# A new order of jobs for one decoder layer on eight cores: the projections, the backward recurrences and the four mixers

**Trace summary.** The page is one execution under the profiler, slowest core; times in us unless marked ns, Lnnn a source line. Parts: engine busy times, 40 slices in busy tenths (PEclk is TensorE's granted clock), DMA queues, the critical chain, the costliest instruction groups (busy, mean ns, idle before and its releaser), DMA issues.

```text
span 659.2 us, 11370 instructions; the slowest of 8 cores (651.3 to 659.2 us)
## 1 busy us (share of the span) xinstructions
PE 603.2 (92%) x4844; PEld 553.8 (84%) x4844; DVE 275.2 (42%) x590; ACT 186.6 (28%) x421; POOL 62.7 (10%) x93
## 2 busy tenths in 40 slices
PE   0996999999999989979999898999999889999995
PEld 0794998899998978978778886886878789999995
DVE  2858424565015145338735614755742541110003
ACT  1742010753335243431112233135344111110001
POOL 1006112000000110034310000001100000000000
PEclk9997899999999999998969877899999989999998
DMA  8505214134302020223000001030003799999600
GB/s 242 176 29 156 95 52 139 57 118 169 98 0 65 1 65 1 88 60 111 1 1 1 33 2 65 1 129 1 1 3 117 220 317 293 308 334 328 239 2 35
DMA packets 23570, 68.46 MB, mean 104 GB/s; under 512 B 3672, under 2 KB 5216, under 8 KB 21600
## 3 DMA queue, kind: packets, MB, share of 16 engines
q1 hardware_dynamic: 22944, 64.98, 30.1%
q0 software_dynamic: 288, 2.10, 1.1%
q10 hardware_dynamic: 288, 0.66, 0.4%
HBM read 66.10 MB, written 1.63 MB: 103 GB/s over the span
## 4 chain that ended last, share of the span: by engine, by line
PE 80%; DVE 10%; ACT 3%; DMA 3%; issue 2%; SPq 0%; POOL 0%; DVEq 0%; ACTq 0%
PE ps L2267 9%; PE ps L2253 8%; PE ps L621 8%; PE ps L623 7%; PE ps L622 7%; PE ps L1304 5%; PE ps L703 5%; PE ps L1330 4%; DMA buffer<-in_x 3%; PE ps L2042 2%; PE ps L1272 2%; PE ps L2242 1%; PE ps L732 1%; PE ps L1561 1%; PE ps L1804 1%
## 5 line engine op out<-in xcount | busy, mean ns | idle before, releaser
L621 PE MATMUL ps<-h_hi,w_in_split 128*128 128x344 f32 (+1 forms) x168 | 58.1, 346 | 17.8 <-DVE h_lo L540 17.3
L621 PE MATMUL ps<-w_in_split,h_hi 128*128 128x256 f32 (+1 forms) x224 | 68.0, 303 | 1.1 <-DVE w_in_split L616 1.1
L623 PE MATMUL ps<-w_in_split,h_lo 128*128 128x256 f32 (+1 forms) x224 | 66.0, 295 | 0.0
L622 PE MATMUL ps<-w_in_split,h_hi 128*128 128x256 f32 (+1 forms) x224 | 66.0, 295 | 0.0
L2267 PE MATMUL ps<-buffer 128*128 128x136 f32 x512 | 59.5, 279 | 0.0
L2267 PEld LDWEIGHTS ps<-buffer 128*128 128x128 f32 x512 | 59.4, 190 | 0.0
L622 PE MATMUL ps<-h_lo,w_in_split 128*128 128x344 f32 (+1 forms) x168 | 56.4, 336 | 0.0
L623 PE MATMUL ps<-h_hi,w_in_split 128*128 128x344 f32 (+1 forms) x168 | 56.1, 334 | 0.0
L2253 PE MATMUL ps<-buffer 128*128 128x136 f32 x448 | 52.3, 279 | 1.3 <-DVE buffer L2348 1.3
L2253 PEld LDWEIGHTS ps<-buffer 128*128 128x128 f32 x448 | 52.0, 190 | 1.5 <-DVE buffer L2348 1.5
L621 PEld LDWEIGHTS ps<-h_hi,w_in_split 128*128 128x128 f32 (+1 forms) x168 | 32.8, 195 | 21.2 <-issue 17.3
(11 more groups left out here) (297 smaller groups left out, 986.0 us busy)
## 6 DMA issues: line engine op xcount, KB each, us to landing
buffer<-in_w_up SPq DMA_DIRECT2D x8, 2048.0 KB, 28.7
buffer<-in_w_down SPq DMA_DIRECT2D x8, 2048.0 KB, 28.8
buffer<-in_w_in SPq DMA_DIRECT2D x9, 1024.0 KB, 6.8
buffer<-in_w_in SPq DMA_DIRECT2D x17, 512.0 KB, 6.8
buffer<-in_x SPq DMA_DIRECT2D x3, 1376.0 KB, 17.0
buffer<-in_w_out SPq DMA_DIRECT2D x4, 1024.0 KB, 5.2
buffer<-in_const_c SPq DMA_DIRECT2D x1, 1408.0 KB, 8.9
buffer<-in_x SPq DMA_DIRECT2D x1, 544.0 KB, 6.9
```

The lines of the kernel that those rows point to most:

```text
L621: pe.matmul(out, a_hi, b_hi, start=first, stop=False)
L622: pe.matmul(out, a_hi, b_lo, start=False, stop=False)
L623: return pe.matmul(out, a_lo, b_hi, start=False, stop=last)
```

**Old kernel.**

| what | value |
|---|---|
| median of 3 runs | 660.9 us (659.8 to 660.97) |
| the profiled execution's own time | 661.29 us |
| its span (slowest core; all cores 651.3 to 659.2) | 659.2 us |
| mean granted TensorE clock, that core | 0.945 |
| PE busy, share of the span | 603.2 us, 92% |
| DVE, ACT, POOL busy | 275.2, 186.6, 62.7 us |
| share of PE in the chain that ended last | 80% (DVE 10%, ACT 3%, DMA 3%, issue 2%) |
| a job T at full clock (starts of its successive products 0.16 us apart, 24 products) | 3.8 us |
| stage B / mixers / output and MLP | to 290 / 290 to about 520 / about 520 to 659 us |
| first front at the seam; second front | starts at 290.55, 1.16 us; at 298.05, 2.08 us |

**Computes.**

```python
h = _rms(x, P['norm_mix_pre'])
proj = jnp.einsum('btd,dc->btc', h, P['w_in'])
hq, hf, hi, hg, rw, sq, sk, sv, gq, gk, gv, ga, gg = _split(proj, IN_WIDTHS)
o_hg, hg_S = _hgrn2(hq, hf, hi, hg, lb, P['hg_norm'], hg_s0)
o_rw, rw_S, rw_shift = _rwkv7(rw, rw_shift0, rw_s0, ...)
o_sb = _sb_blocks(q_h, k_all, v_all, pos0, P['sb_bias']).reshape(B, T, GROUP_WIDTH)
o_gla, gla_S = _gla(gq, gk, gv, ga, gg, P['gla_a2'], P['gla_a_b'], P['gla_norm'], gla_s0)
mix = jnp.concatenate([o_hg, o_rw, o_sb, o_gla], axis=-1)
x = x + _rms(jnp.einsum('btc,cd->btd', mix, P['w_out']), P['norm_mix_post'])
u = jnp.square(jax.nn.relu(jnp.einsum('btd,df->btf', _rms(x, P['norm_ffn_pre']), P['w_up'])))
x = x + _rms(jnp.einsum('btf,fd->btd', u, P['w_down']), P['norm_ffn_post'])
```

**Patch.** The list of stage B: two of the three jobs `T` of `rv0` move ahead of the three `lw`; inside the backward recurrences the slots are filled with units that stood behind them (`gv` of the last two tiles, `sv` of the last), the GLA gates are computed inside recurrence 0, in a buffer of their own, and its `ga` products stand in two groups; the splits of `sv0` and `sv1` move to single `gv` jobs. At the seam: the preparation `la_s0` of the other mixers (VectorE) and the first wide query (GpSimd) go ahead of the wait for the whole of stage B, and so ahead of the presets. In stage C the first pair of tiles does both `front` jobs and then both `nat` jobs, and MERGED is another string of the same streams.

```diff
--- before.py
+++ after.py
@@ -146,19 +146,23 @@
...
             jobs.append(("suffix", x, i))
-        jobs.append(("la_gates",) if x else ("N", "hi", OWN - 2))
+        if x:
+            jobs.append(("la_gates",))
+        jobs.append(("N", "gv", OWN - 1) if x else ("N", "hi", OWN - 2))
         if x == 0:
...
             jobs.append(("suffix", x, i))
-            if i:
-                jobs.append(("N", name, i - 1))
+            if x == 0 and i == 1:
+                jobs.append(("gates", 1))
+            jobs.append(("N", name, i - 1) if i else ("N", "gv", OWN - 2) if x == 0 else ("N", "sv", OWN - 1))
             jobs.append(("state", x, i))
-            if x == 0 and 0 < i <= 3:
-                jobs.extend(("ga", 9 - 3 * i + j) for j in range(3))
-            if x == 0 and i == 1:
+            if x == 0 and i == 3:
+                jobs.extend(("ga", j) for j in range(5))
+            if x == 0 and i == 2:
+                jobs.extend(("ga", j) for j in range(5, NT + 1))
                 jobs.append(("gt",))
...
@@ -173,9 +177,10 @@
...
     jobs.append(("shift", "rk1"))
+    jobs.extend((("T", "rv0", 0), ("T", "rv0", 1)))
     jobs.extend(("lw", 0, g) for g in range(3))
     jobs.append(("scan", 0))
-    all_tokens("rv0")
+    jobs.append(("T", "rv0", 2))
     jobs.append(("rs_cols",))
...
@@ -219,14 +224,12 @@
...
     recurrence(0, "hi")
-    jobs.append(("gates", 1))
-    jobs.extend(("N", "gv", i) for i in (OWN - 1, OWN - 2))
     recurrence(1, "gv")
...
     turn("sv")
-    jobs.extend(("N", "sv", i) for i in range(OWN - 1, -1, -1))
+    jobs.extend(("N", "sv", i) for i in range(OWN - 2, -1, -1))
     return jobs
...
@@ -295,7 +298,9 @@
...
         fill()
-        if len(pair) == 2:
+        if len(pair) == 2 and p == 0:
+            rw[-1:] = [("front", pair[1]), ("nat", pair[0]), ("nat", pair[1])]
+        elif len(pair) == 2:
             rw.append(("front", pair[1]))
...
@@ -337,9 +342,9 @@
...
 
-MERGED = ("iiooiooiioiiooiiiiiiooiioiiiioiioioioiiiiciioiiocoiiociciioicooiiiiiiiociioioiiioiioiciioiioiiii"
-          "oiocoiiooioiciooiiccioiiiiciiiiiiicoiioiiocociocoiiiioicioiociioiiiioocoiioioooiiiociooiioioiioi"
-          "ioociiiiciiiiooiciioiiooiicoocicocoocpcpppcpcppp")
+MERGED = ("iiooiociiiiiiiiiiiiioioioiiioiioiioiioiioiicoiicoiiiooioiiioiiiiociiiiiiioiiooiicicioiociiociooc"
+          "iooioiioioiooiiooocicocoiocoioiiiociiciociiciiooiiiiiiioioiciiooiioiioioicooiiocoiooiocioiiiioii"
+          "ciioioiiiciiooiiiooiciiooiioiiicoocpcpcpcppcpcpp")
 STAGE_C = mixer_stage()
...
@@ -448,6 +453,7 @@
...
         assert KD * OWP <= 6 * GW
+        gate_tmp_gla = at(FREED + 2 * -(-RWP // ALIGN) * ALIGN, NT + 1, P)
         hiT, gvT = at(XS + 5 * (NT + 1) * P, 2, OW), at(FREED + -(-RWP // ALIGN) * ALIGN, 2, OW)
...
@@ -879,7 +885,7 @@
...
         SPLIT_AT = {"rk0": ("rv0",), "rk1": ("rv1",), "own_rr": ("sk0",), "own_rg": ("sk1",),
-                    "sk1": ("gk",), "own_hf": ("hf0",), "own_hq": ("hf1",), "gv0": ("sv0", "sv1")}
+                    "sk1": ("gk",), "own_hf": ("hf0",), "own_hq": ("hf1",)}
 
...
@@ -889,6 +895,9 @@
...
                             split_w_in(dve, UNITS.index(name))
+                for name, i in (("sv0", OWN - 3), ("sv1", OWN - 4)):
+                    if job == ("N", "gv", i):
+                        split_w_in(dve, UNITS.index(name))
                 if job == ("N", "hi", OWN - 3):
...
@@ -1000,7 +1009,7 @@
...
         def gate_tmp(x):
-            return gN if x == 0 else glN[:, 0]
+            return gN if x == 0 else gate_tmp_gla
 
...
@@ -2065,11 +2074,15 @@
...
             page_rows_vector(dve, step)
+            dve.wait_ge(S("la_state"), 2 * (NT + 1))
+            dve.wait_ge(S("la_prefix"), 1)
+            dve.wait_ge(S("const_c_in"), 16)
+            la_vector(dve, step, ("la_s0",))
             stage_b_over(dve)
...
             for item in STAGE_C:
-                if item[0] == "op":
+                if item[0] in ("op", "la_s0"):
                     continue
...
@@ -2085,12 +2098,14 @@
...
         def mixers_gpsimd(pool):
+            la_gpsimd(pool, LA_WIDE[0])
             stage_b_over(pool)
...
             for item in STAGE_C:
-                la_gpsimd(pool, item)
+                if item != LA_WIDE[0]:
+                    la_gpsimd(pool, item)
                 sb_gpsimd(pool, item)
...
```

**Estimate beforehand.** The prediction took TensorE, busy 92% of the span, as the bound, so only its idle time and half clock could be won. It summed 9 + 2 + 3 + 1 = 15 us, giving 646 us, between 637 and 656.

**Effect.** The kernel now needs 3.3% less time.

The changed kernel takes 639.2 us (median) against 660.45 us before (659.8 to 660.97). The ratio is 0.9669, with a 95% interval of 0.9645 to 0.9694: about 21.3 us less. The profiled run took 639.03 us, and the span of its slowest core is 636.9 us.

The account below looks back on a forecast made before the run.

Parts of the forecast that it names:

- The hole at the low-rank products: Before the low-rank products: two jobs T fill TensorE's 6.46 us wait for tanh and avoid half clock; about 11 us, counted 9.
- The discount: At the low-rank products: some of the 11 us may come back as a clock that falls later, so 9 counted.
- The backward recurrences: In the recurrences: more independent units between the 3.1 us of waits for VectorE should save 2 us.
- The seam between projections and mixers: At the seam: second front and earlier wide query end waits, 3 us, and 1 to 2 us of clock; 1 summed.
- the second front in the first wait: At the seam: the second front job fills the first 1.5 us wait of the nat products.
- The wait of 1.7 us for GpSimd, which the earlier wide query was to end: At the seam: the first wide scores wait 1.7 us; moving the wide query earlier ends the other wait there.
- The mixers' order: In the mixers: the new order moves equal work, counted 0 plus or minus 6 us; about 2 us per 4 at half clock.
- The feared opposite: In the mixers: thirteen inverse jobs leave TensorE waiting for evictions, clock falls more, 664 us; slower given chance 0.07.

**Why the prediction was right, and where a step of it failed.**

The forecast was 646 us, in 637 to 656, and 639.2 us were measured: the way was right, the gain was 21.3 us and not 15, and the time lies near the lower end of the range. The main cause is that TensorE, which bounds this kernel, lost both waits and stretches at 1.2 GHz: on the slowest core of each kernel it idles 39.0 us and not 56.0, and its 4,844 products keep it busy 597.9 us and not 603.2. It did so in two places: before the low-rank products of the decay (10.4 us in the median of the cores) and in the mixers (14.6 us in the median, and 9.8 us from the slowest core before to the slowest after).

**The hole at the low-rank products, counted at 9 us (11 by the rows, less 2 for a fall of the clock that might come later instead).** Right. TensorE had waited 6.46 us for ScalarE's tanh and then worked at a granted clock of 0.50. Two independent jobs of 3.8 us put into the hole leave no wait, and the clock stays at 1.00. With these two jobs put back alone the kernel took 648.8 us, 9.6 more, the wait came back with 6.45 us, and the part up to the next landmark took 10.2 us more. So 6.5 us are the wait and about 4 the clock. The Trainium skill says in "TensorE: Matmul & The Clock Gate", section "What's actually happening", that "the default state is throttled, and activity releases the throttle". This trace agrees: 0.50 behind the hole, 1.00 when it is filled. The discount wasn't needed.

**The backward recurrences, counted at 2 us.** Right in size: 81.2 to 79.7 us. VectorE's waits of 1.8 to 3.1 us went, but a new one of 2.1 us for ScalarE took part of it back. No run took this part of the change out alone; but the kernels with the old list of stage B all have 81.2 us here, and those with the new list 79.7, whatever the seam and the mixers' order.

**The seam between projections and mixers, counted at 3 us of waits and 1 of clock.** The size was too small, and its parts were put down to the wrong move. Three moves were made there: the other mixers' preparation on VectorE and GpSimd's first wide query ahead of the wait for all projections, and both fronts (the first products of RWKV) before both nats (its transposes). These three alone, in the kernel before, shortened the mixers by 7.9 us in the median (232.1 to 224.2), and taking them out of the changed kernel lengthened them by 5.9. On the average of the cores the waits are 2 us of this both times. Of the clock, 2.8 us are the half-speed stretch in the first 15 us behind the first front: the changed kernel has it on no core, and it is back on all eight when the moves are taken out. Alone, in the kernel before, the moves took away about half of it (2.6 to 1.2 us). What they brought beyond that lies in falls of the clock later in the mixers, at equal idle time, and can't be put down to them. And it wasn't the second front in the first wait that did it: with front, nat, front, nat put back alone the mixers took 216.0 us against 217.5. The wait of 1.7 us for GpSimd, which the earlier wide query was to end, stands in the changed kernel: with front, nat, front, nat it is gone and one of 1.5 us in front of the nat products stays; with the fronts first it is the other way round. What is left of the three moves is the preparation and the first wide query; these two were not tried apart. One reading was wrong too: the nat products waited 3.0 us before, in two waits of 1.5, and both were put at the seam. The second lies 122 us behind the first front; it stays when the old string of the mixers' order is put back, and goes with the new one.

**The mixers' order (the string MERGED), counted at 0 with plus or minus 6, as it moves equal work.** This is the step that failed. The new string alone took the mixers from 232.1 to 223.7 us, 8.4 less, and the kernel to 653.3 and 655.5 us; with the old string put back alone in the changed kernel the mixers took 222.3 us against 217.5, and the kernel 645.0. So it is worth 4.8 to 8.4 us. Most of it is plain idle time: on the average of the cores TensorE's waits in the mixers fall from 13.3 to 7.5 us with the string alone, as four waits of 1.0 to 1.5 us for VectorE, 5.3 us together, go or shrink. The gain would be 2.3 us larger still, but with the new string the output products take 20.5 us from the first to the last and not 18.2. The profile before named these waits; the sum left three of them out and counted the fourth at the seam. The feared opposite, thirteen inverse jobs in a row that starve TensorE, doesn't show. They stand at about 286 to 296 us, and the timeline of core 4 of the changed kernel has no idle time in front of their products (the first of TensorE's rows):

```profile
285.81 0.82 PE L1289 MATMUL ps<-buffer 128*128 128x128 f32 x6
286.69 2.12 PE L1313 MATMUL ps<-buffer 128*128 128x128 f32 x16
288.65 1.95 PE L1339 MATMUL ps<-buffer 128*128 128x128 f32 x16
290.51 2.05 PE L1313 MATMUL ps<-buffer 128*128 128x128 f32 x16
```

Order and seam alone bring 8.4 and 7.9 us, 16.3 together, and with all of the change the mixers gained 14.6; the difference is no larger than that of two runs of the same mixers, 217.5 and 219.3. The measured time is also held up by the clock of the slowest core: the same program took 214.5 to 222.4 us for the mixers on the eight cores, with 5.1 to 6.4 us of idle time up to the output products. The same page and section of the Trainium skill calls the window in which activity is judged "free-running", not reset when a kernel starts. The trace fits this, as the cores of one program differ by 7.9 us there, but no run here tests it. What isn't settled is which product or gap decides a given fall: no run here moved one job alone against it. Most of the clock's cost that is left, 10.0 of 11.8 us on the average of the cores, lies between 70 and 135 us behind the first front, and no move of this change did much there.

**What to carry to other kernels.**

When TensorE is the bound, add up all its waits in a stage, the ones of 1 us too, and price each together with the granted clock behind it: a hole of 6.5 us cost about 10. The waits that an order of jobs leaves were most of what the order was worth here (5.3 us of waits, 4.8 to 8.4 us of time); read that sum before calling a new order neutral. Where the clock falls in a stage full of short products differs between cores that run the same program, so compare the medians of all cores by stage, not one core's span, and run the same code twice to see how far the medians agree.

**What the runs showed of the hardware.**

- Nearly equal waits, unequal clock: with one program (the kernel before with the three moves at the seam) and 10.7 and 11.4 us of idle time, two cores took 213.8 and 204.7 us for the mixers, at clocks of 0.89 and 0.93.
- An idle time of 1.75 of 4 us behind the seam left the clock of the changed kernel at 1.00; with 2.9 of 4 us idle in the kernel before it fell to 0.50. But the idle time alone doesn't tell: over the first 15 us behind the seam of the kernel before, one core idled 4.0 us at a mean clock of 0.77, and another 5.8 us at 1.00.
